# Weight halves behind and ahead of other work in three stages of a two-block transformer kernel

**Profiler page.** How to read it: one execution, slowest core, us unless ns; L and a number is a source line. 1 busy time by engine, 2 the same in 40 slices (tenths; PEclk the granted TensorE clock), 3 DMA queues, 4 the chain that set the end, 5 groups by cost and what they waited for, 6 DMA issues and landing times.

```text
span 1494.1 us, 25874 instructions
## 1 busy us (share of the span) xinstructions
PE 1405.5 (94%) x11094; PEld 1152.2 (77%) x11094; DVE 702.9 (47%) x1084; ACT 544.6 (36%) x852; POOL 20.4 (1%) x15
## 2 busy tenths in 40 slices
PE   6999998999999999999999978899999896999997
PEld 5899987979766656656665567789999785899996
DVE  5766885446521111111111166766565647566554
ACT  3555773145211111111111154554333446534342
POOL 0000003100000000000000000000000000000000
PEclk9999999899999999999999989999999998999999
DMA  9434423016779999999999981135455521255520
GB/s 394 178 137 169 175 108 114 2 57 273 316 296 424 425 426 424 427 423 427 424 427 423 426 359 53 67 145 211 169 194 185 211 85 43 104 206 188 191 84 29
DMA packets 31473, 351.98 MB, mean 236 GB/s; under 512 B 3088, under 2 KB 3344, under 8 KB 4880
## 3 DMA queue, kind: packets, MB, share of 16 engines
q1 hardware_dynamic: 31232, 349.49, 58.1%
q10 hardware_dynamic: 144, 1.05, 0.2%
HBM read 349.48 MB, written 1.05 MB: 235 GB/s over the span
## 4 chain that ended last, share of the span: by engine, by line
PE 78%; DVE 11%; ACT 5%; DMA 3%; issue 2%; DVEq 0%; ACTq 0%
PE psum L433 76%; DMA ring<-in_w 3%; DVE slot_lo L1776 2%; ACT pages L1192 2%; PE psum L523 1%; ACT mix_hi L1216 1%; DVE pages L2294 1%; ACT w_hi L1216 1%; DVE pages L1956 1%; PE psum L818 1%; DVE pages L2298 1%; DVE tiny L1724 1%; DVE pages L2327 0%; DVE pages L2389 0%; DVE pages L2297 0%
## 5 line engine op out<-in xcount | busy, mean ns | idle before, releaser
L433 PE MATMUL psum<-pages 64*64 64x64 f32 (+11 forms) x3280 | 320.0, 313 | 22.1 <-ACTq L1682 6.2
L433 PEld LDWEIGHTS psum<-pages 128*64 128x64 f32 (+4 forms) x3280 | 228.2, 154 | 98.8 <-issue 47.8
L433 PE MATMUL psum<-ring,pages 128*64 128x256 f32 (+1 forms) x1556 | 210.3, 423 | 4.0 <-DMA ring<-in_w 3.5
L433 PE MATMUL psum<-x_hi,gu_hi 128*128 128x256 f32 x704 | 199.7, 284 | 0.1
L433 PE MATMUL psum<-x_hi,gu_lo 128*128 128x256 f32 x704 | 199.2, 283 | 0.0
L433 PE MATMUL psum<-x_lo,gu_hi 128*128 128x256 f32 x704 | 199.2, 283 | 0.0
L433 PEld LDWEIGHTS psum<-ring,pages 128*64 128x64 f32 x1556 | 110.8, 137 | 89.0 <-issue 40.7
L1776 DVE TENSOR_TENSOR slot_lo<-ring,mix_hi 128x2048 fp32r<-128x2048 f32 x44 | 101.7, 2314 | 82.3 <-ACT mix_hi L1216 82.2
L433 PEld LDWEIGHTS psum<-x_hi,gu_hi 128*128 128x128 f32 x704 | 134.9, 192 | 2.2 <-DVE x_lo L1763 0.5
L433 PEld LDWEIGHTS psum<-x_lo,gu_hi 128*128 128x128 f32 x704 | 134.9, 192 | 1.6
L433 PEld LDWEIGHTS psum<-x_hi,gu_lo 128*128 128x128 f32 x704 | 134.9, 192 | 0.0
(11 more groups left out here) (227 smaller groups left out, 2211.2 us busy)
## 6 DMA issues: line engine op xcount, KB each, us to landing
ring<-in_w SPq DMA_DIRECT2D x58, 2048.0 KB, 24.9
pages<-in_w SPq DMA_DIRECT2D x38, 2048.0 KB, 25.2
ring<-in_ffn SPq DMA_DIRECT2D x44, 1536.0 KB, 6.2
ring<-in_w_in SPq DMA_DIRECT2D x16, 2048.0 KB, 8.4
ring<-in_e_in SPq DMA_DIRECT2D x3, 2048.0 KB, 38.1
ring<-in_w_pa SPq DMA_DIRECT2D x2, 2048.0 KB, 7.7
ring<-in_w_pb SPq DMA_DIRECT2D x2, 2048.0 KB, 8.0
ring<-in_w_o SPq DMA_DIRECT2D x2, 2048.0 KB, 7.3
```

Source lines behind the costliest of these rows:

```text
L433: return pe.matmul(o, lhsT, rhs, start=start, stop=stop, skip_group_check=True)
```

**Timings so far.**

| | before |
|---|---|
| median of 3 runs | 1495.36 us |
| profiled execution, its time | 1495.94 us |
| profiled execution, its span | 1494.1 us |
| TensorE products busy | 1405.5 us, 94% |
| TensorE weight loads busy | 1152.2 us, 77% |
| VectorE busy | 702.9 us, 47% |
| ScalarE busy | 544.6 us, 36% |
| GpSimd busy | 20.4 us, 1% |
| chain that ended last, by engine | TensorE 78%, VectorE 11%, ScalarE 5%, DMA 3%, issue 2% |
| mean granted clock of TensorE | 0.974 |

**Computes.**

```python
# first block, token mixer
qkv = silu(causal_dwconv(dn_qkv, dn_conv_w))
q, k, vv = split(qkv)
q = q * rsqrt(sum(q * q, -1) + eps)
k = k * rsqrt(sum(k * k, -1) + eps)
o = gated_delta_rule(q, k, vv, g, beta)
...
merged = sigmoid(gate_a) * (y_a @ w_pa) + sigmoid(gate_b) * (y_b @ w_pb)
# second block, layer 0
proj = rmsnorm(h) @ w_in
oA = mla_causal_attention(qA, kA, vA)
oB = dilated_attention(qB, kB, vB, slopes)
h = h + concat([oA, oB]) @ w_out
# second block, layer 1
qkv = rmsnorm(h) @ w_qkv
h = h + swa_sink_attention(q, k, v, sinks, slopes) @ w_out
# after each layer
h = h + (silu(gate) * up) @ w_down
```

**Change tried.** Three reorders and three fills. In the mixer, the squares of the queries are taken before the next weight half, and the scaling of the queries stands before a `split_low`. In both attention stages ScalarE's weight copies and evacuations move from before the copy of the transposed probabilities (`between`) to behind it (`behind`), one copy goes ahead of the first attention, and VectorE's subtractions come one step later. In the second attention's projections the first queries come before the values, and the halves of this stage use three high buffers with their own distance of reuse (`behind=`). `idle_products(n, bank)` issues n products of constants (128x128 by 128x512) into a bank that is overwritten later; three calls are new, of 2, 1 and 1 products.

```diff
@@ -432,15 +432,15 @@
             def mm(o, lhsT, rhs, start, stop):
                 return pe.matmul(o, lhsT, rhs, start=start, stop=stop, skip_group_check=True)
 
-            def split_chunk(item, c, high, done, size=CHUNK_SIZE):
-
-                split_pairs.append((item, c, high, done, size))
+            def split_chunk(item, c, high, done, size=CHUNK_SIZE, behind=2):
+
+                split_pairs.append((item, c, high, done, size, behind))
                 pe.wait_ge(S("w_split"), len(split_pairs))
 
-            def split_unit(name, item, pair, high, x, halves=(0, 1), bank=None, ready=None):
+            def split_unit(name, item, pair, high, x, halves=(0, 1), bank=None, ready=None, behind=2):
 
                 if 0 in halves:
-                    split_chunk(item, pair, high, (name,))
+                    split_chunk(item, pair, high, (name,), CHUNK_SIZE, behind)
                     take(name, bank)
                 o = bank_of(name)
                 w = {"hi": high.rearrange("p (k c) -> p k c", c=256), "lo": chunk_of(slot_low[slot_no(item_no[item])], pair)}
@@ -466,14 +466,14 @@
 
             halves_read = [0]
 
-            def tokens_half(part, i, item, c, high, x, ready=None, width=HALF, blocks=(0, 1), banks=(None, None)):
+            def tokens_half(part, i, item, c, high, x, ready=None, width=HALF, blocks=(0, 1), banks=(None, None), behind=2):
 
                 names = [f"{part}{NB * i + b}" for b in range(NB)]
                 size = KD // 2 * width
                 if 0 in blocks:
                     if c == 0:
                         halves_read[0] += 1
-                    split_chunk(item, c, high, (names[-1],) if c else ("halves_read", halves_read[0]), size)
+                    split_chunk(item, c, high, (names[-1],) if c else ("halves_read", halves_read[0]), size, behind)
                 w = {"hi": high[:, 0:size].rearrange("p (k c) -> p k c", c=width),
                      "lo": chunk_of(slot_low[slot_no(item_no[item])], c, width, size)}
                 for b in blocks:
@@ -562,6 +562,7 @@
                 for n, (wp, xp) in enumerate(PARTS):
                     last = mm(o[0:16, 0:T], wab_part[wp][:, k, :], h_part[xp][:, k, :], k == 0 and n == 0, k == KD - 1 and n == 2)
             give(last, "ab_rows")
+            idle_products(2, 7)
             project_tokens("gm_v", [("gm_v", 0), ("gm_v", 1)])
             pe.wait_ge(*evacuated("ab_rows"))
             o = take("ab", 7)
@@ -669,6 +670,7 @@
                         chunk_pairs(f"Z{lv}_{g}", 6 + g, lambda j, r: (XT[r, unit(g, j), :], Y[r, unit(g, j), :]))
                     chunk_pairs(f"ZT{lv}_{g}", g, lambda j, r: (Y[r, unit(g, j), :], XT[r, unit(g, j), :]))
 
+            idle_products(1, 6)
             for g in range(2):
                 pe.wait_ge(*evacuated(f"ZT4_{g}"))
             pe.wait_ge(*V("vb_ready", 1))
@@ -772,6 +774,7 @@
             mm(o[:, 32:64], table("before"), pick[:, 1, :], False, True)
             mm(o[:, 64:96], ones, pick[:, 0, :], True, False)
             give(mm(o[:, 64:96], ones, pick[:, 1, :], False, True), "rank")
+            idle_products(1, (place["rank"][0] + 1) % len(PROJ_BANKS))
 
             def gather(hh, width=2 * CAP, bank=None):
 
@@ -1133,15 +1136,16 @@
                 for n, (wp, xp) in enumerate(PARTS):
                     last = mm(o[:, 0:T], w[wp][:, k, 0:P], x[xp][:, k, :], k == 0 and n == 0, k == KD - 1 and n == 2)
             give(last, "kS")
+            w_kv = w
+            split_unit("qS0", ("o_in", 0), 0, page_high[6], x)
             o = take("vS")
             for b in range(NB):
                 for k in range(KD):
                     for n, (wp, xp) in enumerate(PARTS):
-                        last = mm(o[:, b * P:(b + 1) * P], x[xp][:, k, b * P:(b + 1) * P], w[wp][:, k, P:2 * P],
+                        last = mm(o[:, b * P:(b + 1) * P], x[xp][:, k, b * P:(b + 1) * P], w_kv[wp][:, k, P:2 * P],
                                   k == 0 and n == 0, k == KD - 1 and n == 2)
             give(last, "vS")
             release(("o_kv", 0), "vS")
-            split_unit("qS0", ("o_in", 0), 0, page_high[6], x)
             qS, kS = fm(2), page(11)[:, 0:T]
             vS = page(11)[:, T:2 * T].rearrange("p (b c) -> p b c", b=NB)
             swa = (lambda i: (qS[half_of(i), i // 2, :], kS[half_of(i), :]), lambda g, b: vS[:, b, half_of(g)])
@@ -1151,21 +1155,21 @@
             def late_fill(i):
 
                 if i == 0:
-                    split_unit("qS1", ("o_in", 0), 1, page_high[3], x, bank=2)
+                    split_unit("qS1", ("o_in", 0), 1, page_high[3], x, bank=2, behind=None)
                 elif i < 3:
-                    split_unit("qS2", ("o_in", 1), 0, page_high[4], x, (i - 1,), 3)
+                    split_unit("qS2", ("o_in", 1), 0, page_high[4], x, (i - 1,), 3, behind=None)
                 elif i < 5:
-                    split_unit("qS3", ("o_in", 1), 1, page_high[3], x, (i - 3,), 2)
+                    split_unit("qS3", ("o_in", 1), 1, page_high[5], x, (i - 3,), 2, behind=4)
                 elif i >= 8:
-                    tokens_half("o_out", 0, ("o_out", 0), 0, page_high[4], y, split_ready(4), blocks=(i - 8,), banks=(2, 3))
-
-            pe.wait_ge(*V("kvS_ready", 2))
-            attend(heads, late_fill, {2 * n: ("qS_ready", n + 1) for n in range(4)}, {})
-            tokens_half("o_out", 0, ("o_out", 0), 1, page_high[3], y, split_ready(4))
-            tokens_half("o_out", 1, ("o_out", 1), 0, page_high[4], y, banks=(0, 1))
+                    tokens_half("o_out", 0, ("o_out", 0), 0, page_high[3], y, split_ready(4), blocks=(i - 8,), banks=(2, 3), behind=3)
+
+            pe.wait_ge(*V("kvS_ready", 1))
+            attend(heads, late_fill, {2 * n: ("qS_ready", n + 1) for n in range(4)}, {0: ("kvS_ready", 2)})
+            tokens_half("o_out", 0, ("o_out", 0), 1, page_high[4], y, split_ready(4), behind=3)
+            tokens_half("o_out", 1, ("o_out", 1), 0, page_high[3], y, banks=(0, 1))
             for i in range(2):
                 turn_piece("ffn1", 2, i, 2 + i)
-            tokens_half("o_out", 1, ("o_out", 1), 1, page_high[3], y)
+            tokens_half("o_out", 1, ("o_out", 1), 1, page_high[4], y)
             ffn("ffn1", 1)
 
 
@@ -1204,11 +1208,11 @@
             def split_high(count):
 
                 while highs[0] < count:
-                    item, c, high, _, size = split_pairs[highs[0]]
+                    item, c, high, _, size, behind = split_pairs[highs[0]]
                     n = item_no[item]
                     act_e.wait_ge(landed[slot_no(n)], 16 * nth_landing(n))
-                    if highs[0] >= 2:
-                        done = split_pairs[highs[0] - 2][3]
+                    if behind and highs[0] >= behind:
+                        done = split_pairs[highs[0] - behind][3]
                         if len(done) == 2:
                             act_e.wait_ge(*V(*done))
                         else:
@@ -1326,6 +1330,9 @@
                             bias=col("b_in", 16 + first + 2 * n + half))
                     act_e.wait_ge(*V("staged", at + 1))
                     act_e.sem_inc(free[place[name][0]], 1)
+                    if s == 2:
+                        act_e.wait_ge(*V("qk_silu", 8 + 2 * n + 2))
+                        act(fm(7)[:, 2 * n:2 * n + 2, :], fm(2)[:, 2 * n:2 * n + 2, :], ACT.Square, "q_squared")
                     next_high()
                     for half in range(2 if part != "dn_v" else 0):
                         k = 2 * n + half
@@ -1333,10 +1340,9 @@
                     for b2 in (at - 3, at - 2):
                         if b2 >= 0:
                             silu_block(b2)
-                    if s:
-                        to, src, what = ((8, 3, "k_squared"), (7, 2, "q_squared"))[s - 1]
-                        act_e.wait_ge(*V("qk_silu", 8 * (s - 1) + 2 * n + 2))
-                        act(fm(to)[:, 2 * n:2 * n + 2, :], fm(src)[:, 2 * n:2 * n + 2, :], ACT.Square, what)
+                    if s == 1:
+                        act_e.wait_ge(*V("qk_silu", 2 * n + 2))
+                        act(fm(8)[:, 2 * n:2 * n + 2, :], fm(3)[:, 2 * n:2 * n + 2, :], ACT.Square, "k_squared")
                     if part == "dn_v" and n == 1:
                         inverse_norm("k", 8)
             for at in (22, 23):
@@ -1500,7 +1506,7 @@
                 st.settle()
                 act(rstd, rstd, ACT.Exp, "norm_rstd", scale=-0.5)
 
-            def attend(heads, sink, between):
+            def attend(heads, sink, between, behind):
 
                 for i in range(len(heads) + 1):
                     if i < len(heads):
@@ -1530,6 +1536,7 @@
                         st.settle()
                         for h2 in range(2):
                             act_e.sem_inc(free[place[f"{sec}t{n}_{h2}"][0]], 1)
+                    behind(i)
 
             def gate_up_high(nm, layer, j, steps):
 
@@ -1634,29 +1641,27 @@
             st.settle()
```

(82 more changed lines are left out.)

**Predicted.** TensorE was taken to bound the kernel, busy 1405.5 of 1494.1 us. Terms 3.5 + 5.5 + 3 + 1 = 13 us, taken as about 10, gave 1485.5 us, 8 in 10 between 1479 and 1492.5.

**Effect.** The edit saved 1.7% of the run time.

The kernel after takes 1469.41 us (median of 4 runs, 1468.48 to 1471.92) against 1495.44 us before (median of 4, 1493.15 to 1495.56): a ratio of 0.9832, 95% interval 0.9815 to 0.9849.

A forecast was written before the change was run, and what follows sets the result against it.

The forecast's parts named there:

- the estimate of 5 to 6 us for that stage: Second attention: of 9.5 us of chain that leaves or overlaps, 5 to 6 counted, as TensorE has its own products there.
- 9.5 us of copies and subtractions: Second attention: one copy and subtraction (4.1 us) plus three copies of 1.8 us leave the chain or overlap VectorE's maxima.
- The mechanism it gave for that stage: Second attention: one copy-subtraction pair and one more copy move to the projections ahead; other copies run during VectorE's maxima; 5 to 6 us.
- The discount for uncovered waits: Whole kernel: waits that go uncover others, so the summed 13 us was taken as about 10.
- The first attention: First attention: three or four copies leave the chain; of 8.5 us TensorE idle time, 3 counted.
- the 3.5 us forecast: Convolutions: query scalings and squares go ahead of VectorE's weight-half subtraction; 3.5 of 7.8 us TensorE idle time.
- The start: Kernel start: two constant products fit TensorE's 2.54 us wait for the first weight half, after which its clock sags; about 1 us.
- The other constant products: The two new constant products not at the start; counted as nothing.
- The way to the other side: Copies behind the transposed probabilities delay weight halves for TensorE's fill products, its clock falls: 1499 us; slower given 0.09.

**Why the prediction was wrong.**

The forecast was the right direction and the wrong size: 10 us faster, 1485.5 us with 1479 to 1492.5 as range, against 1469.4 us measured.

- **The main cause of the outcome is the second attention: 14.6 of the 26.5 us between the two traces.** With this stage alone put back the kernel took 1482.4 us instead of 1469.4. In that stage ScalarE now evacuates the third and fourth query unit one step earlier, and the last two weight halves are copied two steps and subtracted one step earlier. With the evacuations alone at their old steps the kernel took 1476.3 us and the stage 74.3, with the halves alone at theirs 1476.8 and 75.8 us; the stage took 66.0 and 68.1 us in two traces with both early, and 80.6 before. Each thus holds about half of the gain. TensorE computes the scores of a pair one step ahead of ScalarE and VectorE. An evacuation that stands behind the exponentials of the step in which the next scores need it takes that lead away (waits of 1.22 and 4.09 us before), and so does a subtraction that stands in front of the operation that frees the scores' bank (a wait of 4.6 us when the evacuations alone came early). The kernel before with the evacuations alone one step earlier took 1493.6 us, no less than it took without. Which of the stage's other edits the evacuations need to be worth something (the halves' step, the halves ahead of the stage, the buffers) was not taken apart.
- **The step that failed is the estimate of 5 to 6 us for that stage, which gained 13 to 14.6.** It counted 9.5 us of copies and subtractions that leave the chain and cut them, because TensorE has its own products there. That cut was not read from the profile: TensorE's idle time in the stage was 16.5 us, and half of it went. The working looked at the places inside a step; that evacuations and halves move to an earlier step is not in it. (The description of the change says that VectorE's subtractions come one step later in both attention stages; in the second they come one step earlier.) So it did not see TensorE's three waits for evacuations in that stage, 6.2 us. It also had no term for the clock, although the granted clock of 0.89 stood beside the idle time: the same products took 64.1 us at 0.89 and 57.5 us at 1.00, 6.6 us by themselves. And it put a weight copy and a subtraction into every head pair, where the program has four such steps of nine.
- **The mechanism it gave for that stage was only in part right.** With the two halves no longer split ahead of the stage the kernel took 1472.2 us, 2.8 us more, which is not clear of noise. Letting the copies run behind the probabilities' copy shows no gain: with copies and evacuations in front of it again, in the same steps, the kernel took 1468.2 us.
- **The discount for uncovered waits, from 13 to 10 us, went the wrong way.** Uncovered waits are real here, as the kernel before with the earlier evacuations shows, but the change removes both of the pair.
- **The first attention was forecast too low as well: 3 us, against 5.5 between the two traces.** TensorE's idle time there fell from 12.3 to 7.2 us. In six other traces with the same instructions as the kernel after the stage took 115.0 to 115.4 us, for 118.0 in the kernel after and 123.5 before: there the clock stayed at 1.00 throughout, so 5.5 us is the low end and 8 the usual gain. No run took that stage apart; its cause is open, but here too evacuations came a step earlier.
- **The convolutions gained 2.8 of the 3.5 us forecast** (55.6 to 52.8 us), but the stretch behind them, up to the first products of the recurrent state, took 2.1 us longer (56.8 to 58.9 us), at a granted clock of 0.94 for 0.97. This loss is not shown to be the change's: the old order took 58.8 us there in a second trace, and the new order 57.2 to 59.0 us in seven (58.7 in the one without the constant product there). From TensorE's first long unbroken stretch up to those products it took 222.2 and 225.7 us in two traces with the old order and 219.6 to 222.9 us in seven with the new, so about 2 us seem left of the 3.5, not settled.
- **The start gained 1.7 us where about 1 was forecast**, and the mechanism, a filled wait that keeps the clock, held in the main. The projection behind the filled wait took 11.2 us in all six traces. Behind the empty wait it took 12.8, 12.5 and 11.2 us in three: the clock did not fall every time, so the products saved about 1 us on the average of these traces.
- **The other constant products were counted as nothing**, and that stands, although the router's stretch gained 3.1 us. Its clock was 0.90 before and 1.00 after, but it was 1.00 too, and the stretch as long (32.2 us), in the kernel without the product behind the ranks.
- **The way to the other side did not come:** no weight half arrived late in the second attention; TensorE's waits for them there went from 1.9 us to none.

The Trainium skill, on its page "TensorE: Matmul & The Clock Gate", section "HAM oscillation — how this bites in real kernels", says that where a long enough wait for data falls between groups of products, the engine drops back to the low clock and the next group starts slow. The trace of the kernel before agrees: behind the wait of 4.09 us, 20 instructions took 3.13 us, against 1.73 us for 20 of the same form elsewhere in that stage.

**What to carry to other kernels.**

When two engines feed a third one in a pipeline, count for every filler (a copy, an evacuation) the step in which its result is needed, and place it a step before; its place inside the step showed no effect here. Such delays can hide each other: remove one and time the kernel, and nothing may happen until the second is gone, so judge them together. For the most that a stage can gain, take its idle time and add the busy time that a low granted clock has stretched: 16.5 us, and 64.1 - 64.1 x 0.89 = 7.1 us here, of which 13 to 14.6 us came.

**What the runs showed that was not expected.**

The clock falls at different places in executions of the same instructions. Up to the second attention the kernel with copies in front again is the kernel after, instruction for instruction, yet the router's 40 instructions took 8.86 us in its trace and 7.17 us in that of the kernel after:

```profile
401.63 8.86 PE L433 MATMUL psum<-pages 128*128 128x36 f32 x40
```

```profile
401.62 7.17 PE L433 MATMUL psum<-pages 128*128 128x36 f32 x40
```

About 1.7 us in one stretch thus come and go between executions, and a stretch of one trace is not evidence for an edit at that size. The same wait need not have the same effect: in the first attention TensorE waits 2.62 us ahead of six transposes in all seven traces that have these instructions, and behind it the clock fell in one, that of the kernel after, where the stage took 2.6 to 2.9 us longer. The clock's two levels show in slices of 4 us: from 1252 to 1256 us of the kernel before, the end of the wait of 4.09 us and the slow products behind it, the granted clock was 0.50, the lower level of 1.2 GHz.
